# The sums of a grid convolution move from SBUF to PSUM, in a two-layer mixer kernel

### What is the reference?

```python
def conv_glu(h, row_len, w_up, ffn_conv_w, w_down):
    u, gt = jnp.split(h @ w_up, 2, axis=-1)      # (1024 -> 2 x 2816)
    gt = grid_conv3x3(gt, ffn_conv_w, row_len)   # 3x3 taps for each feature; the context has 3 taps of 1 row
    return (jax.nn.gelu(gt) * u) @ w_down        # (2816 -> 1024)
...
    x = x + gate2 * conv_glu(h, row_len, w_up, ffn_conv_w, w_down)
```

### What was edited?

The convolution of gate blocks 1 to 21 gathers its sums in PSUM banks 2 to 5 (`conv_acc`, and `conv_ctx` for the context) in place of the SBUF tile `fa`; only block 0 stays in `fa`. The gelu reads PSUM and writes `fa`, and the next convolution waits for it. The products of the up steps, which had four places of two banks, share the two places that are left (banks 0, 1 and 6, 7): P3 and P2 follow P5 in one, P6, P7 and P4 follow P1 in the other, and the places swap from step to step. The gelus, the evictions and the refills of G are put in another order. The low halves of the inputs T1 to T4 of the down matrix, which GpSimd made, are made by VectorE, all seven of a chunk in the odd step ahead of it. The banks at the end of the kernel are numbered anew to fit (not shown).

```diff
...
 
     def up_bank(m, p):
 
-        return {P5: 0, P3: 0, P2: 1}.get(p, 2 if m % 2 else 3)
+        first, second = (0, 3) if m % 2 else (3, 0)
+        return second if p in (P5, P3, P2) else first
 
     def down_bank(m, p, q):
 
-        a, b = ((3, 0), (1, 2)) if (m - UP_STEPS) % 2 == 0 else ((1, 2), (3, 0))
+        a, b = ((1, 2), (3, 0)) if (m - UP_STEPS) % 2 == 0 else ((3, 0), (1, 2))
         return (b if p in (P5, P3, P2) else a)[q]
 
     def added(m, p, q):
...
 
     def tail_free(ob):
 
-        return side_free[ob % 2], (S0 + 1 - ob % 2) // 2 + ob // 2 + 1
+        return side_free[(S0 + ob) % 2], (S0 + ob) // 2 + 1
+
+
+    conv_acc = ps[:, 2:6, 0:4 * GRID].rearrange("p b (r c) -> p b r c", c=GRID)
+    conv_ctx = ps[:, 2, 4 * GRID:4 * GRID + CTX]
 
     def units(eng, lo, hi, body):
 
...
                 pool.wait_ge(s["gelu_done"], f + 1)
                 gp.tensor_tensor(fa[:, f % 3, HT:T], fa[:, f % 3, HT:T], copy_u3[:], ALU.mult).then_inc(s["p22_done"], 1)
 
-            def chunk_low(c, name):
-
-                read = {"T1": 2, "T2": 4, "T3": 3, "T4": 4}[name]
-                input_low(4 + 7 * c + PARTS.index(name) + 1, 4 + 4 * c + read, fl[c % 2][name][:],
-                          fs[c % 2][name][:], fh[c % 2][name][:])
-
             after(pool, "h_ready", len(NORM2))
             sum_1(0)
             sum_2(0)
...
             sum_3(1)
             form_low(FORMS + S4)
             for m in range(1, STEPS - 1):
-                c = (m - UP_STEPS) // 2 + 1
-                ahead = m > UP_STEPS and m % 2 and c < GROUPS
                 form_low(FORMS * m + S3)
-                if m == UP_STEPS:
-                    chunk_low(0, "T3")
-                if ahead:
-                    chunk_low(c, "T1")
                 form_low(FORMS * m + A12)
-                if ahead:
-                    chunk_low(c, "T2")
                 sum_1(m + 1)
                 sum_2(m + 1)
                 form_low(FORMS * m + A22)
-                if m == UP_STEPS:
-                    chunk_low(0, "T4")
-                if ahead:
-                    chunk_low(c, "T3")
                 form_low(FORMS * (m + 1) + A11)
                 form_low(FORMS * (m + 1) + S1)
-                if ahead:
-                    chunk_low(c, "T4")
                 if m < UP_STEPS:
                     c22(m)
-                if m == UP_STEPS - 1:
-                    chunk_low(0, "T1")
                 form_low(FORMS * (m + 1) + S2)
                 sum_4(m + 1)
-                if m == UP_STEPS - 1:
-                    chunk_low(0, "T2")
                 sum_3(m + 1)
                 form_low(FORMS * (m + 1) + S4)
             m = STEPS - 1
...
             def gelu(f):
 
                 act.wait_ge(s["fc_done"], f + 1)
-                A(fa[:, f % 3, :], fa[:, f % 3, :], ACT.Gelu_apprx_tanh).then_inc(s["gelu_done"], 1)
+                if not f:
+                    A(fa[:, 0, :], fa[:, 0, :], ACT.Gelu_apprx_tanh).then_inc(s["gelu_done"], 1)
+                    return
+                A(fa[:, f % 3, 0:LAT].rearrange("p (b n) -> p b n", b=4), ps[:, 2:6, 0:4 * GRID], ACT.Gelu_apprx_tanh)
+                A(fa[:, f % 3, LAT:T], conv_ctx, ACT.Gelu_apprx_tanh).then_inc(s["gelu_done"], 1)
 
             def form_high(i):
 
...
             stage_gate(2, B_FFN + 3)
             gate_in(1)
             gelu(0)
-            CONV_END = {0: {P2: 1}, 1: {P7: 2}, 2: {P6: 3}, 3: {P5: 4}, 4: {P1: 5, P2: 6}, UP_STEPS - 1: {P3: FB - 1}}
+            GELU = {0: {P7: 1}, 1: {P6: 2}, 2: {P5: 3, P2: 4}}
+            GATE = {0: {P7: 2}, 1: {P6: 3}, 2: {P5: 4, P2: 5}}
             for m in range(UP_STEPS):
                 for p in range(FORMS):
                     if p in (P1, P5, P6, P7):
...
                     if m == 0 and p == P1:
                         form_high(S4)
                     form_high(FORMS * m + p + 4)
-                    f = CONV_END.get(m, {P2: m + 2}).get(p)
+                    f = GELU.get(m, {P3: m + 2}).get(p)
                     if f is not None:
                         gelu(f)
-                        if f < FB - 1:
-                            gate_in(f + 1)
+                    f = GATE.get(m, {P2: m + 3}).get(p)
+                    if f is not None and f < FB:
+                        gate_in(f)
                     if m == UP_STEPS - 1:
                         for name in {P3: ("B11", ), P7: ("T1", ), P2: ("T2", "B22"), P4: ("T3", "B21", "T4")}.get(p, ()):
                             chunk_high(0, name)
...
                     after(dve, "gt_in", f)
                 else:
                     dve.wait_ge(side_free[B_FFN % 2], B_FFN // 2 + 1)
-                dst = fa[:, f % 3, 0:LAT].rearrange("p (r c) -> p r c", c=GRID)
-                dctx = fa[:, f % 3, LAT:T]
+                if f:
+                    dve.wait_ge(s["gelu_done"], f)
+                    if f == 1:
+                        dve.wait_ge(side_free[(B_FFN + 2) % 2], (B_FFN + 2) // 2 + 1)
+                    dst, dctx, rows = conv_acc, conv_ctx, lambda ap: ap.rearrange("p (b r) c -> p b r c", b=4)
+                else:
+                    dst, dctx, rows = fa[:, 0, 0:LAT].rearrange("p (r c) -> p r c", c=GRID), fa[:, 0, LAT:T], lambda ap: ap
                 w = lambda t: cst[:, C_FFN + FB * t + f:C_FFN + FB * t + f + 1]
                 for dy in range(3):
                     for dx in range(3):
-                        src = gs[:, dy:dy + ROWS, dx:dx + GRID]
+                        src = rows(gs[:, dy:dy + ROWS, dx:dx + GRID])
                         if not dy and not dx:
                             V.tensor_scalar(dst, src, w(0), None, ALU.mult)
                             last = V.tensor_scalar(dctx, gc[:, 0:CTX], w(3), None, ALU.mult)
...
 
             def part_low(c, name):
 
-                after(dve, "form_sum", 4 + 4 * c + {"B11": 1, "B22": 3, "B21": 4}[name])
+                after(dve, "form_sum", 4 + 4 * c + {"B11": 1, "T1": 2, "T2": 4, "B22": 3, "T3": 3, "B21": 4, "T4": 4}[name])
                 after(dve, "form_high", 4 + 7 * c + PARTS.index(name) + 1)
                 V.tensor_tensor(fl[c % 2][name][:], fs[c % 2][name][:], fh[c % 2][name][:].bitcast(F32),
                                 ALU.subtract).then_inc(s["form_low_dve"], 1)
 
             conv9(0)
-            conv9(1, {1: (first_up, 0), 6: (c12, 0)})
+            first_up(0)
+            conv9(1, {5: (c12, 0)})
             c11(0)
-            conv9(2, {1: (c21, 0), 7: (c12, 1)})
-            conv9(3, {2: (c11, 1), 4: (c21, 1)})
-            conv9(4, {1: (c12, 2), 5: (c11, 2), 7: (c21, 2)})
-            conv9(5, {4: (c12, 3), 7: (c11, 3)})
-            for f in range(6, FB - 1):
-                conv9(f, {1: (c21, f - 3), 7: (c12, f - 2)})
-                c11(f - 2)
-            conv9(FB - 1, {1: (c21, UP_STEPS - 2), 7: (lambda c: part_sum(c, "T1"), 0)})
+            conv9(2, {2: (c21, 0)})
+            c12(1)
+            conv9(3, {4: (c11, 1), 7: (c21, 1)})
+            conv9(4, {4: (c12, 2), 7: (c11, 2)})
+            for f in range(5, FB):
+                conv9(f, {0: (c21, f - 3)})
+                if f < FB - 1:
+                    c12(f - 2)
+                    c11(f - 2)
             m = UP_STEPS - 1
+            part_sum(0, "T1")
             c12(m)
             part_sum(0, "T2")
             part_low(0, "B11")
             c11(m)
             part_sum(0, "T3")
             part_sum(0, "T4")
+            part_low(0, "T1")
             c21(m)
-            part_low(0, "B22")
+            part_low(0, "T2")
 
             def add(m, p, q):
 
...
                 for p in range(FORMS):
                     for q in range(2):
                         add(m, p, q)
-                    if m == UP_STEPS and p == P1:
-                        part_low(0, "B21")
+                    if m == UP_STEPS and p in (P1, P5, P6, P3):
+                        part_low(0, {P1: "B22", P5: "T3", P6: "B21", P3: "T4"}[p])
                     if c < GROUPS:
                         if m % 2 == 0 and p in (P3, P7, P2, P4):
                             part_sum(c, {P3: "T1", P7: "T2", P2: "T3", P4: "T4"}[p])
-                        if m % 2 and p in (P5, P3, P7):
-                            part_low(c, {P5: "B11", P3: "B22", P7: "B21"}[p])
+                        if m % 2:
+                            part_low(c, PARTS[p])
                     elif m % 2 and p in (P5, P6):
                         k = (P5, P6).index(p)
                         dve.wait_ge(s["pH_ready"], k + 1)
...
                 for p in range(FORMS):
                     i = FORMS * m + p
                     pe.wait_ge(s["wl_ready"], S0 + i + 1)
-                    if p == P1 and m > 1:
-                        after(pe, "out_done", 3 * (m - 2) + 3)
-                    if m == 1 and p == P1:
-                        pe.wait_ge(side_free[1], (B_FFN + 2) // 2 + 1)
-                    if p in (P5, P2):
+                    if p == P1 and m:
```

(27 more changed lines are left out.)

### Where does the old version spend its time?

How to read it: one execution, slowest core, us unless ns; L and a number is a source line. 1 busy time by engine, 2 the same in 40 slices (tenths; PEclk the granted TensorE clock), 3 DMA queues, 4 the chain that set the end, 5 groups by cost and what they waited for, 6 DMA issues and landing times.

```text
span 1607.1 us, 26340 instructions
## 1 busy us (share of the span) xinstructions
PE 1454.0 (90%) x10534; PEld 1401.7 (87%) x10534; DVE 1229.8 (77%) x1573; ACT 601.4 (37%) x1109; POOL 972.1 (60%) x535
## 2 busy tenths in 40 slices
PE   4999999999999999978697889898988978999997
PEld 2888999999989999967687888898888978999996
DVE  4643463579978973369998899999999997888867
ACT  5321443321367772243322323333233333333324
POOL 0111113540324541336797899999999979999960
PEclk9999999999999999999798899999999988999999
DMA  9744124432454684201011121121212244333203
GB/s 320 276 176 165 40 106 150 138 109 70 141 155 127 197 289 149 84 30 53 15 68 42 53 71 56 68 83 51 74 57 68 81 189 174 127 111 117 82 28 118
DMA packets 92108, 181.03 MB, mean 113 GB/s; under 512 B 20172, under 2 KB 53524, under 8 KB 89684
## 3 DMA queue, kind: packets, MB, share of 16 engines
q1 hardware_dynamic: 88100, 169.72, 30.8%
q10 hardware_dynamic: 3456, 7.87, 1.3%
q0 software_dynamic: 432, 1.77, 0.3%
HBM read 140.99 MB, written 38.35 MB: 112 GB/s over the span
## 4 chain that ended last, share of the span: by engine, by line
PE 47%; DVE 26%; issue 11%; POOL 11%; ACT 3%; DMA 1%; SPq 0%; DVEq 0%; ACTq 0%; POOLq 0%
PE ps L2935 20%; DVE fa L2677 15%; PE ps L2937 10%; POOL wL L1622 5%; PE ps L3191 5%; PE ps L1413 5%; DVE fa L2679 4%; PE ps L3194 2%; DVE fa L2675 1%; POOL fl0T L1616 1%; DVE fa L2674 1%; POOL sumQ L1631 1%; DVE fa L2707 1%; PE ps L2864 1%; POOL fl1T L1616 1%
## 5 line engine op out<-in xcount | busy, mean ns | idle before, releaser
L2677 DVE SCALAR_TENSOR_TENSOR fa<-G,cst,fa 128x1024 f32<-128x1024 f32 x176 | 370.9, 2108 | 4.7
L2935 PE MATMUL ps<-hH,wH 128*128 128x384 f32 x696 | 238.2, 342 | 1.2 <-DVE hL L2272 1.2
L1539 POOL TENSOR_TENSOR wL<-raw,wH 128x1024 fp32r<-128x1024 f32 x32 | 80.2, 2507 | 259.2 <-ACT wH L1859 258.7
L2937 PE MATMUL ps<-hL,wH 128*128 128x384 f32 x696 | 233.5, 335 | 0.0
L1622 POOL TENSOR_TENSOR wL<-sumQ,wH 128x512 fp32r<-128x512 f32 x120 | 208.2, 1746 | 32.9 <-ACT wH L2107 32.9
L1622 POOL TENSOR_TENSOR wL<-raw,wH 128x512 fp32r<-128x512 f32 x90 | 167.2, 1867 | 12.6 <-ACT wH L2107 12.6
L2935 PE MATMUL ps<-hH,wL 128*128 128x384 f32 x696 | 158.5, 335 | 0.0
L2107 ACT ACTIVATE wH<-sumQ 128x512 fp32r<-128x512 f32 x120 | 75.0, 626 | 187.1 <-PE ps L3191 83.3
L2935 PEld LDWEIGHTS ps<-hH,wH 128*128 128x128 f32 x696 | 131.2, 188 | 8.8 <-issue 6.7
L3191 PE MATMUL ps<-hH,wH 128*128 128x288 f32 x480 | 134.8, 295 | 2.9 <-POOL wL L1622 2.9
L3194 PE MATMUL ps<-hL,wH 128*128 128x288 f32 x480 | 134.7, 296 | 0.0
(11 more groups left out here) (447 smaller groups left out, 4349.8 us busy)
## 6 DMA issues: line engine op xcount, KB each, us to landing
raw<-wts SPq DMA_DIRECT2D x103, 512.0 KB, 4.2
araw<-wts SPq DMA_DIRECT2D x48, 512.0 KB, 6.3
p_d<-fa SPq DMA_DIRECT2D x22, 576.0 KB
X<-xT SPq DMA_DIRECT2D x8, 1152.0 KB, 13.5
kv<-tok_d SPq DMA_DIRECT2D x16, 512.0 KB, 5.3
fs0B<-p_d SPq DMA_DIRECT2D x9, 576.0 KB, 6.3
tok_d<-stage ACTq DMA_DIRECT2D x18, 256.0 KB, 2.1
gb<-grow_d SPq DMA_DIRECT2D x18, 256.0 KB, 4.2
```

The costliest lines, as they stand in the source:

```text
L1539: nc.gpsimd.tensor_tensor(weight(1, u4), raw[:, u4 % RAW, :], weight(0, u4).bitcast(F32), ALU.subtract).then_inc(s["wl_ready"], 1)
L2677: last = V.scalar_tensor_tensor(dst, src, w(3 * dy + dx), dst, ALU.mult, ALU.add)
L2935: last = M(out, lhs, rh[:, c], start=(k == 0 and not lo), stop=(lo and k == kts - 1))
L2937: M(out, lhs, rl[:, c], start=False, stop=False)
```

### How fast was the old version?

| | before |
|---|---|
| time, median of 3 runs | 1608.76 us (1607.78 to 1609.01) |
| the profiled execution, its own time | 1608.97 us |
| its span in the profile | 1607.1 us |
| TensorE busy | 1454.0 us, 90% |
| TensorE weight load busy | 1401.7 us, 87% |
| VectorE busy | 1229.8 us, 77% |
| ScalarE busy | 601.4 us, 37% |
| GpSimd busy | 972.1 us, 60% |
| chain that ended last, by engine | PE 47%, DVE 26%, issue 11%, POOL 11%, ACT 3% |
| its costliest line on VectorE | `DVE fa L2677` 15% |

### What did the forecast say?

The prediction took VectorE's ring of taps, evictions and ScalarE's refill of G to set the 25.0 us step. Twenty steps at 22.9 us save about 45 us, the down stage gives back about 5 us: 1568 us, range 1542 to 1598.

### Did it help?

Change in run time: -5.0%.

The changed kernel takes 1528.38 us (median of 4 runs, 1525.08 to 1535.80) against 1608.88 us beside it: a ratio of 0.9502, 95% interval 0.9464 to 0.9541, so about 80 us less. The profiled execution took 1529.64 us, its span in the profile is 1527.8 us.

A forecast was written before the change was run, and what follows sets the result against it.

The forecast's parts named there:

- a tap would fall from 2.1 us to an estimated 1.3 us: VectorE's 1024-column taps, up steps: with sums in PSUM, one SBUF operand remains; eight taps save about 6.5 us a step.
- GpSimd would fall to about 18 us a step: GpSimd in the up steps, busy 48.75 us of 50 before: its work falls to about 18 us a step.
- the ring of taps, evictions, the product P2 and the refill of G: Up steps: taps 14, evictions 2.5, P2 3.3, refill 2, an estimated 22 us; TensorE needs 22 to 23; step taken as 22.9.
- 20 steps, with a slow first one, would save about 45 us: Up stage: steps of 22.9 us in place of 25.0 us, over 20 steps, save about 45 us.
- the low halves on VectorE would give back about 5 us in the down steps: Down stage: VectorE takes four low halves a chunk at about 2.0 us each; odd steps hold some 26 us, losing about 5.
- The strongest way to a slower time: Up steps: PSUM taps still cost 2 us, P2 waits, step 27 us, kernel about 1650 us; slower overall given 0.11.

### Why was the prediction right in its mechanism and too small in its size?

The main cause of the 80 us is that VectorE's taps and GpSimd's operations no longer hold each other up at SBUF. Before, a tap took 2.10 us and one of GpSimd's low halves 1.79 us; with the sums in PSUM they take 1.29 and 1.30 us. It is shown from both sides: with the sums put back into SBUF and all else of the change kept, the kernel took 1677.5 us, against 1609.6 us for the kernel before and 1528.4 us for the changed one; and the kernel before, its sums in SBUF, took 1530.3 us with taps of 1.30 us when GpSimd's operations in steps 2 to 19 were cut to 32 columns and the rest of their results left out.

How that looks in a timeline (start, duration), first of VectorE and then of GpSimd, in the kernel before:

```profile
1030.15 2.20 DVE L2677 SCALAR_TENSOR_TENSOR fa<-G,cst,fa 128x1024 f32<-128x1024 f32 x1
1032.28 1.38 DVE L2679 SCALAR_TENSOR_TENSOR fa<-G,cst,fa 128x128 f32<-128x128 f32 x1
1033.69 2.33 DVE L2677 SCALAR_TENSOR_TENSOR fa<-G,cst,fa 128x1024 f32<-128x1024 f32 x1
...
1031.23 2.27 POOL L1622 TENSOR_TENSOR wL<-sumQ,wH 128x512 fp32r<-128x512 f32 x1
1033.46 1.47 POOL L1659 TENSOR_TENSOR copy_u<-copy_u,copy_p 128x576 f32<-128x576 f32 x1
1035.01 2.29 POOL L1662 TENSOR_TENSOR fa<-fa,copy_u 128x576 f32<-128x576 f32 x1
```

and in the kernel after:

```profile
1027.95 1.29 DVE L2669 SCALAR_TENSOR_TENSOR ps<-G,cst,ps 128x1024 f32<-128x1024 f32 x1
1029.15 0.35 DVE L2671 SCALAR_TENSOR_TENSOR ps<-G,cst,ps 128x128 f32<-128x128 f32 x1
1029.53 3.94 DVE L2669 SCALAR_TENSOR_TENSOR ps<-G,cst,ps 128x1024 f32<-128x1024 f32 x3
...
1030.33 1.30 POOL L1636 TENSOR_TENSOR sumQ<-raw 128x512 f32<-128x512 f32 x1
1031.71 1.31 POOL L1643 TENSOR_TENSOR sumQ<-sumQ,raw 128x512 f32<-128x512 f32 x1
1032.98 1.29 POOL L1627 TENSOR_TENSOR wL<-raw,wH 128x512 fp32r<-128x512 f32 x1
```

Before, a tap and one operation of GpSimd share 2.2 to 2.3 us, which is 0.3 to 0.4 us less than the 1.30 and 1.30 us that they take alone put together; a tap of the context, 128 columns, takes 1.38 us, most of it a wait, for with GpSimd's operations cut it takes 0.35 us. After, three taps in 3.94 us and three operations of GpSimd run side by side, each as if alone, and the tap of the context takes 0.35 us. The Trainium skill, "SBUF — State Buffer", section "Who interferes with whom", states it: a VectorE instruction with two SBUF inputs contends with a GpSimd instruction that reads SBUF, one with at most one SBUF input, outside the 2-port performance modes, does not. The traces agree, with the numbers above.

Point by point:

- That a tap would fall from 2.1 us to an estimated 1.3 us, by the price of other VectorE operations with one PSUM operand: right, 1.29 us. The forecast did not name the two short taps of the context in a step, which fell from 1.38 to 0.35 us each.
- That GpSimd would fall to about 18 us a step: right; its 13 operations at 1.30 to 1.44 us make 17.2 us. It was needed, too: with five more operations of 576 columns in each of the steps 1 to 18 GpSimd was full again and the kernel took 1558.1 us, 30 us more.
- That the ring of taps, evictions, the product P2 and the refill of G would fit under TensorE's own pace, and a step would take 22.9 us: nearly right, 22.6 us over 14 steps (22.1 us in later executions), with TensorE busy all the time.
- That 20 steps, with a slow first one, would save about 45 us: this is the step that failed. It priced all steps at the 25.0 us of the middle ones. The up steps and the turn to the down steps saved 77.4 us (549.2 us before, 471.8 us after): 35.9 us in steps 4 to 18, not far from the forecast (14 x 2.1 us is 29 us), but another 35.9 us already before that, and 5.6 us behind. From its eviction after P2 of step 0 to that of step 4 VectorE has five convolutions to make, each some 24 us long with slow taps and the evictions among them, so these evictions came 35.4, 32.6, 27.5 and 25.4 us apart; after the change 24.4, 24.4, 23.2 and 22.6 us. That is 26.4 of the 35.9 us; the other 9.5 us lie between the first product and the first of these evictions (45.0 us before, 35.5 us after). It is the taps here too, and not the new order: the four steps took 128.8 us with the sums put back into SBUF and 89.0 us in the kernel before with GpSimd's operations cut. While it waited there, TensorE also ran slower: its mean granted clock between 850 and 900 us was 0.83 before and 1.00 after.
- The end of the up steps was left out of the sum. ScalarE's last gelu stood in its queue ahead of the copy that TensorE needed, and waited for VectorE's last tap: in the timeline of ScalarE before

```profile
1314.36 1.16 ACT L2093 ACTIVATE fa<-fa 128x1152 f32<-128x1152 f32 x1 [11.46 <-DVE fa L2677]
```

  with TensorE's wait behind it, between 1290 and 1326 us,

```profile
PE ps L3191 <- ACT copy_u L2131: 8.8, 1, 8.8
```

  and after the change the gelu comes at 1238.08 us with no wait that the timeline shows:

```profile
1238.08 1.01 ACT L2077 ACTIVATE fa<-ps 128x1024 f32<-128x1024 f32 x1
```

  From the last P2 to the first down product it was 15.4 us before and 3.8 us after. It was 3.7 us too when GpSimd made the low halves of T1 to T4 as before (1232.1 to 1235.8 us), so the moved low halves did not bring it; and it was 4.4 us in the kernel before with GpSimd's operations cut (1239.7 to 1244.1 us), where neither the new places and order nor the moved low halves were there to bring it. Of these 11.6 us only 5.6 us stand behind the eviction after P2 of step 18, because that eviction came later against TensorE's products before the change: 15.8 us ahead of the last P2, and 21.8 us after the change.
- That the low halves on VectorE would give back about 5 us in the down steps: not so, the runs show no difference either way. The two kernels took 1530.8 and 1529.8 us on one chip, with the low halves on VectorE and on GpSimd, and the changed kernel's down steps took 237.9 and 242.6 us in two profiles, against 241.0 us before. Together the forecast was 45 us saved and 5 us given back, where the first profiles show 77.4 us saved in the up steps and their end, 3.1 us in the down steps and 1.2 us lost ahead of them.
- The strongest way to a slower time, taps that stay at 2 us with P2 in the ring, at about 1650 us: it did not come, but the kernel with the sums put back into SBUF and the new order kept is close to that case (taps of 1.80 us), and took 1677.5 us.

### What carries over to other kernels?

Where two engines are both nearly full, look whether the same instruction is shorter in a stretch where the other engine rests: if it is, the two share something, and a pair of their operations may cost nearly the sum of both (here 2.2 to 2.3 us, against 2.6 us). Here, taking the sums of the one out of SBUF made the operations of both shorter. It pays wherever either sets the pace. When the gain of a step is summed over a stage, take the length of each step from the trace, the first and the last ones above all: they had the most to gain here, as much as the fourteen steps in the middle.

### What did the runs show of the hardware that was not expected?

- A tap with two float32 tensors in SBUF and an undisturbed GpSimd takes 1302 ns for 1024 columns, with its sum in PSUM 1289 ns: PSUM is not faster by itself. The Trainium skill, "Vector Engine (DVE) Microarchitecture Reference", section "7. Points that are easy to get wrong", says that this instruction with two SBUF sources that are not bf16 has half the throughput; by that, the kernel before would have kept slow taps with GpSimd almost idle. The measurement shows no such thing: the slow taps came from GpSimd.
- TensorE's pace with no gaps differs between executions of one kernel at a granted clock of 1.00: 374 and 382 matmuls of 288 columns in 50 us, 133.7 and 130.9 ns each. What makes the difference, the chip among other things, stays open.
- With the sums back in SBUF, where TensorE waited 4.7 us in every step, its mean granted clock fell from 1.00 to 0.90 and its longest matmul of 288 columns took 582 ns at a median of 293 ns: a wait in this ring cost more than its own length.
